# Engine orders of a hybrid mixer layer: halo copies in two halves, PSUM copies ahead of sigmoids, five side banks, single LayerNorm steps, x squared in place, residual rows loaded from ScalarE's queue

### What does this kernel compute?

```python
u = rms_norm(h, g_pre_mix)
z_pool, v_conv, g_conv, gate_a, gate_b = split(u @ w_in)          # 1024, 1024, 1024, 2048, 2048
d = mean_over_window(z_pool) - z_pool                             # windows 2, 4, 8, 16 over 4 channel groups
y_a = (einsum(d, w_grp) * pool_scale) @ w_pool_out
a = v_conv * sigmoid(g_conv)
c = causal_depthwise_conv(a, w_dw, 31 taps) + b_dw
y_b = silu(layer_norm(c, ln_g, ln_b)) @ w_conv_out
m = sigmoid(gate_a) * y_a + sigmoid(gate_b) * y_b
h = h + rms_norm(m @ w_o, g_post_mix)
u = rms_norm(h, g_pre_mlp)
h = h + rms_norm(square(relu(u @ w_up)) @ w_down, g_post_mlp)
```

### What was edited?

It changes orders, buffers and queues in the mixer; the arithmetic is the same. The convolution's halo is copied in two parts of 16 transfers, each after two of the shuffles and not all after four. ScalarE's order in a gate step is changed, and the sigmoid of C12 comes after the second copy. `pooled`, `convolved` and the later `cv` groups take five banks and not three, since the squares of x no longer use banks 6 and 7 but are written over x. The LayerNorm's statistics come two steps earlier, and its eight steps are spread one or two at a time. The gated conv output is written over the gate in SBUF and not over its bank. All 32 `next_u` stand in the w_o steps, four a step. Rows of x for the residual are issued by ScalarE, each after a square, and no longer by SyncE. In `chain`'s stretch the wait for the norm of half 0 and the first `mlp_input` come six steps later. The orders of `m_asum`, `pool` and the convolution sums in the front, and of the last sums of y in pass 1, are changed.

```diff
+    ysq = piece(8, "ysq")
...
-    XQ_AT = {("gb", 2): (0, 4), ("gb", 3): (4, 8), ("co", 1): (8, 16), ("gb", 4): (16, 20), ("gb", 5): (20, 24),
-             ("co", 2): (24, 32)}
-    NU_AT = {("gb", 6): (0, 2), ("gb", 7): (2, 5), ("co", 3): (5, 8), ("wo", 0): (8, 10), ("wo", 1): (10, 13),
-             ("wo", 2): (13, 16), ("wo", 3): (16, 19), ("wo", 4): (19, 22), ("wo", 5): (22, 25), ("wo", 6): (25, 28),
-             ("wo", 7): (28, 32)}
+    XQ_AT = {("gb", 2): (0, 6), ("gb", 3): (6, 12), ("gb", 4): (12, 16), ("gb", 5): (16, 21), ("gb", 6): (21, 27),
+             ("gb", 7): (27, 32)}
+    NU_AT = {("wo", 0): (0, 4), ("wo", 1): (4, 8), ("wo", 2): (8, 12), ("wo", 3): (12, 16), ("wo", 4): (16, 20),
+             ("wo", 5): (20, 24), ("wo", 6): (24, 28), ("wo", 7): (28, 32)}
+
+    LN_AT = {("ga", 5): (0,), ("ga", 6): (1, 2), ("ga", 7): (3, 4), ("gb", 0): (6,)}
+    LN_PO = {(0, 4): 5, (1, 3): 7}
...
             def side_bank(step, by):
 
-                i = 3 * (1 - side[0]) + side[1] % 3
+                o = 3 * (1 - side[0])
+                i = (o, o + 1, o + 2, 6, 7)[side[1] % 5]
                 side[1] += 1
...
             def conv_ready(s, j):
-                if j == 0:
-                    if s == 0:
-                        e.wait_ge(am_in, 256)
-                    else:
-                        e.wait_ge(dve_done, T.at("dve", "ahalo", s))
+                if s == 0 and j % 4 == 0:
+                    e.wait_ge(am_in[j // 4], 256)
+                if s == 1 and j == 0:
...
-                    if s == 1 and at == 3:
+                    if s == 1 and at == 4:
                         h_norm(0, 0)
...
-                        if (kind, t) == ("ga", 6):
+                        if (kind, t) == ("ga", 4):
                             ln_sums(s)
...
-                    if s == 0 and (kind, t) == ("co", 2):
+                    if s == 0 and (kind, t) == ("co", 3):
...
+            def row_x(n):
+                e.dma_start(out=rowX[n % 5], in_=x_d[n % 16][:, cols(0, n // 16)]).then_inc(rowX_in[n % 5], 16)
...
                                 h_square(0, n_hq)
+                                if n_hq + 5 < 32:
+                                    row_x(n_hq + 5)
                                 n_hq += 1
...
                 def x_square(i):
                     h, k = i // 16, i % 16
                     e.wait_ge(xs_in[k // 4], 16 * (h + 1))
-                    if i >= 2:
-                        e.wait_ge(dve_done, T.at("dve", "a1", (i - 2) // 16, (i - 2) % 16))
-                    e.activation(out=banks[6 + i % 2], in_=xs[:, k, :], func=AF.Square).then_inc(
+                    e.activation(out=xs[:, k, :], in_=xs[:, k, :], func=AF.Square).then_inc(
                         act_done, T.up("act", "q1", h, k))
 
                 pend = None
@@ -970,15 +979,17 @@
                         q = (kind, s, t)
                         gate_copy(q, 0)
                         if pend is not None:
-                            gate_end(pend)
+                            gate(pend, "C21", bank_of("C21", *pend))
                         if kind == "ga" and t in (5, 6):
                             grp_evict(s, t - 3)
                         gate_copy(q, 1)
+                        if pend is not None:
+                            gate(pend, "C12", gq_of(pend, 1))
+                        gate_copy(q, 2)
                         gate(q, "C11", gq_of(q, 0))
-                        gate_copy(q, 2)
                         gate(q, "C22", gq_of(q, 2))
                         pend = q
-                        if (kind, t) == ("ga", 7):
+                        if (kind, t) == ("ga", 5):
                             ln_root(s)
...
-                        if (kind, t) == ("gb", 6):
+                        if (kind, t) == ("co", 3):
...
+                            e.activation(out=ysq if (oc, h) == (15, 1) else bk, in_=bk, func=AF.Square).then_inc(
+                                act_done, T.up("act", "yq", s, h, oc))
...
-                    e.tensor_tensor(out=bk, in0=bk, in1=gs[j // 2 % 2][:, j % 2, h, :], op=ALU.mult).then_inc(
-                        dve_done, T.up("dve", "ybg", s, h, j))
+                    part = gs[j // 2 % 2][:, j % 2, h, :]
+                    e.tensor_tensor(out=part, in0=bk, in1=part, op=ALU.mult).then_inc(dve_done, T.up("dve", "yb", s, h, j))
...
-                    e.wait_ge(dve_done, T.at("dve", "ybg", s, h, j))
-                    add(at, bank_of("yb", s, h, j), at, "m", s, h, j)
-                    T.value[("dve", "yb", s, h, j)] = T.now.get("dve", 1)
+                    e.wait_ge(dve_done, T.at("dve", "yb", s, h, j))
+                    add(at, gs[j // 2 % 2][:, j % 2, h, :], at, "m", s, h, j)
...
-                    add(xacc[h], banks[6 + i % 2], xacc[h], "a1", h, k)
+                    add(xacc[h], xs[:, k, :], xacc[h], "a1", h, k)
...
-                        if (kind, t) == ("ga", 6):
+                        if (kind, t) == ("ga", 4):
                             ln_stats()
-                        if (kind, t) == ("ga", 7):
-                            ln_norm(0)
-                            ln_norm(1)
-                        if kind == "gb" and t < 2:
-                            for i in range(4 * t + 4 - 2 * t, 6 + 2 * t):
+                        if (kind, t) in LN_AT:
+                            for i in LN_AT[kind, t]:
                                 ln_norm(i)
                     elif kind == "cv":
...
-                        if t == 0:
-                            ln_norm(2)
-                            ln_norm(3)
+                            if (t, n) in LN_PO:
+                                ln_norm(LN_PO[t, n])
...
+            def front_end(s, sum_c, sum_q, pool):
+                pool(2)
+                pool(3)
+                for n in range(4):
+                    sum_c(n)
+                    sum_q(n)
+                if s == 1:
+                    for which in range(3):
+                        m_asum("u", 1, which, 0)
+                        m_asum("u", 1, which, 1)
+                pool(4)
+                pool(5)
+                for n in range(4, 8):
+                    sum_c(n)
+                    sum_q(n)
+                m_sums(("ga", s, 0))
+                e.wait_ge(mm_done, T.at("mm", "z", s, 7, 1))
+                m_asum("u", s, 3, 0)
+                m_asum("u", s, 3, 1)
 
             steps = room_steps(0)
             glu, pool, sum_c, sum_q = steps[:4]
@@ -1742,23 +1766,8 @@
             pool(1)
             for j in range(2, 8):
                 glu(j)
-            for j in range(2):
-                pool(2 + j)
-                for n in (2 * j, 2 * j + 1):
-                    sum_c(n)
-                    sum_q(n)
-            pool(4)
-            pool(5)
-            for which in range(3):
-                m_asum("u", 0, which, 0)
-                m_asum("u", 0, which, 1)
-            for n in range(4, 8):
-                sum_c(n)
-                sum_q(n)
-            e.wait_ge(mm_done, T.at("mm", "z", 0, 7, 1))
-            m_asum("u", 0, 3, 0)
-            m_asum("u", 0, 3, 1)
-            m_sums(("ga", 0, 0))
+                m_asum("u", 0, (j - 2) // 2, j % 2)
+            front_end(0, sum_c, sum_q, pool)
             mixer(0, steps)
...
-            e.wait_ge(act_done, T.at("act", "NH", 0, 0))
             for c in range(20, 34):
-                if c == 29:
+                if c == 27:
                     glu(4)
                     glu(5)
+                if c == 26:
+                    e.wait_ge(act_done, T.at("act", "NH", 0, 0))
                 chain(0, c, 2)
-                mlp_input(0, 0, c - 20, u2s[:, c - 20, :])
-            for k in range(14, 16):
+                if c >= 26:
+                    mlp_input(0, 0, c - 26, u2s[:, c - 26, :])
+            for k in range(8, 16):
                 mlp_input(0, 0, k, u2s[:, k, :])
...
+            for o in range(4):
+                y_stat(("wo", 1, 6), o)
...
-                if s == 0 and c + 5 < 32:
-                    row_x(c + 5)
...
-            for i in range(4):
-                shuffle_a(0, i)
-            for p in range(4):
-                for q in range(4):
-                    e.dma_start(out=aq[32 * p:32 * p + 32, :, q, 4:8], in_=halo_m[32 * q:32 * q + 32, :, p, :]).then_inc(
-                        am_in, 16)
+            def halo(i):
+                e.wait_ge(dve_done, T.at("dve", "glu", 0, 4 * i + 3))
+                for p in range(4):
+                    for q in range(4):
+                        e.dma_start(out=aq[32 * p:32 * p + 32, 4 * i:4 * i + 4, q, 4:8],
+                                    in_=halo_m[32 * q:32 * q + 32, 4 * i:4 * i + 4, p, :]).then_inc(am_in[i], 16)
+
+            shuffle_a(0, 0)
+            shuffle_a(0, 1)
+            halo(0)
+            shuffle_a(0, 2)
+            shuffle_a(0, 3)
+            halo(1)
...
-                        e.wait_ge(act_done, T.at("act", "q1", 0, 4 * g + 3))
```

(46 more changed lines are left out.)

### What does the profiler show before the change?

One profiled execution on the slowest core, in us unless ns is written; L12 is line 12 of the kernel. 1 busy time (PEld: TensorE's weight loads), 2 busy tenths in 40 slices (PEclk: granted clock), 3 DMA queues, 4 the chain that ended last, 5 costly groups with the idle time before them and its releaser, 6 DMA issues.

```text
span 3106.3 us, 42289 instructions; the slowest of 8 cores (3071.8 to 3106.3 us)
## 1 busy us (share of the span) xinstructions
PE 2875.6 (93%) x13843; PEld 1342.8 (43%) x13884; DVE 1703.9 (55%) x2502; ACT 1074.8 (35%) x1889; POOL 123.7 (4%) x237
## 2 busy tenths in 40 slices
PE   5988989799796999998999999999999999789997
PEld 2444434344343444443444444444444444234446
DVE  6327355576646554455667544333336667565647
ACT  3123442233333442223655555555411113111133
POOL 0000000000000000000000000000000000000000
PEclk9989999899898999999999999999999999899998
DMA  6655547468794644464898667666756665995674
GB/s 165 111 94 100 98 83 160 98 122 168 181 223 84 119 82 84 80 150 84 180 207 198 133 138 175 130 131 133 151 118 136 138 149 111 193 209 98 143 156 163
DMA packets 186884, 425.07 MB, mean 137 GB/s; under 512 B 19376, under 2 KB 113840, under 8 KB 156976
## 3 DMA queue, kind: packets, MB, share of 16 engines
q0 software_dynamic: 33552, 245.91, 46.5%
q1 hardware_dynamic: 116256, 142.89, 15.6%
q10 hardware_dynamic: 36864, 33.57, 3.2%
HBM read 588.47 MB, written 71.30 MB: 212 GB/s over the span
## 4 chain that ended last, share of the span: by engine, by line
PE 75%; DVE 8%; DMA 7%; issue 4%; SPq 3%; ACT 2%; DVEq 0%; ACTq 0%; POOLq 0%
PE pb L666 41%; PE pb L477 16%; PE pb L369 5%; PE pb L361 5%; PE pb L747 3%; PE pb L675 2%; DMA out<-rowH 2%; SPq L1984 1%; DMA rowX<-x 1%; DMA rowH<-h_keep 1%; DVE pt L1188 1%; DMA u_keep<-u2s 1%; PE pb L425 1%; PE pb L381 1%; DVE xacc L1188 1%
## 5 line engine op out<-in xcount | busy, mean ns | idle before, releaser
L666 PE MATMUL pb<-rawH,wslot 128*128 128x512 f16 x1952 | 446.0, 381 | 13.4 <-DVE yacc L1188 8.0
L1064 ACT ACTIVATE qp<-pb 128x512 f32<-128x512 f32 x342 | 202.8, 593 | 672.1 <-PE pb L666 659.7
L666 PE MATMUL pb<-rawU,wslot 128*128 128x512 f16 x1696 | 384.2, 379 | 0.0
L1188 DVE TENSOR_TENSOR qp<-qp,pb 128x512 f32<-128x512 f32 x192 | 131.9, 687 | 390.5 <-ACT qp L1064 242.6
L666 PEld LDWEIGHTS pb<-rawH,wslot 128*128 128x128 f16 x1952 | 191.8, 98 | 249.2 <-issue 24.1
L369 PE MATMUL pb<-u,tile 128*128 128x512 f16 x1344 | 294.4, 381 | 0.0
L477 PE MATMUL pb<-u,tile 128*128 128x512 f16 x1024 | 241.7, 387 | 20.9 <-ACT gq L926 9.2
L666 PEld LDWEIGHTS pb<-rawU,wslot 128*128 128x128 f16 x1696 | 165.9, 98 | 200.1 <-issue 0.2
L1188 DVE TENSOR_TENSOR gq<-gq,pb 128x512 f32<-128x512 f32 x96 | 66.0, 687 | 276.5 <-ACT gq L926 142.5
L1188 DVE TENSOR_TENSOR f<-f,pb 128x512 f32<-128x512 f32 x185 | 126.7, 685 | 135.7 <-PE pb L666 91.9
L369 PEld LDWEIGHTS pb<-u,tile 128*128 128x128 f16 x1344 | 131.5, 98 | 159.2 <-issue 4.8
(11 more groups left out here) (224 smaller groups left out, 3715.5 us busy)
## 6 DMA issues: line engine op xcount, KB each, us to landing
wslot<-w_up POOLq DMA_DIRECT2D x64, 1024.0 KB, 9.2
tile<-w_in POOLq DMA_DIRECT2D x56, 1024.0 KB, 10.7
wslot<-w_dn POOLq DMA_DIRECT2D x56, 1024.0 KB, 9.2
hid_keep<-st ACTq DMA_DIRECT2D x256, 128.0 KB, 6.1
tile<-w_cv POOLq DMA_DIRECT2D x16, 1152.0 KB, 9.6
tile<-w_o POOLq DMA_DIRECT2D x16, 1024.0 KB, 10.8
rawH<-hid_keep SPq DMA_DIRECT2D x16, 1024.0 KB, 21.6
rawU<-hid_keep SPq DMA_DIRECT2D x16, 1024.0 KB, 18.3
```

The costliest lines, as they stand in the source:

```text
L666: inst = e.matmul(bk, lhsT=wslots[n % 3][:, blk, k, :], rhs=rhs[:, k, :], start=(start and k == 0), stop=(k == 7), skip_group_check=not start)
L1064: e.activation(out=qp[at % 6], in_=banks[3 * (n % 2) + src], func=AF.Copy).then_inc(act_done, T.up("act", "r%d" % (i + 1), n))
L1188: return e.tensor_tensor(out=out, in0=a, in1=b, op=ALU.add).then_inc(dve_done, T.up("dve", *step))
```

### How long did it take before?

| what | before |
|---|---|
| median of 3 runs | 3132.16 us (3099.76 to 3527.15) |
| the profiled execution: time / span | 3107.8 us / 3106.3 us |
| cores: span, mean granted clock | 3071.8 to 3106.3 us, 0.969 to 0.976 |
| PE / DVE / ACT busy | 2875.6 / 1703.9 / 1074.8 us |
| 0 to 100 us: PE busy, granted clock | 64.40 us, 0.91 |
| 200 to 300 us | 84.29 us, 0.88 |
| 500 to 600 us | 84.25 us, 0.93 |
| 800 to 900 us | 79.33 us, 0.90 |
| 900 to 1000 us | 76.53 us, 0.88 |
| 1300 to 1400 us | 99.11 us, 1.00 |
| 1600 to 2500 us | 899.80 us, 1.00 |
| PE waits for the sum of squares of x, of y (DVE xacc, yacc L1188) | 8.5 us once, 8.0 us once |
| DMA share, 800 to 900 us | 0.89 |
| starts of VectorE's `next_u` groups in w_o steps 1 to 4 of pass 0 | 677.78, 689.86, 701.95, 714.04 us: 12.1 us a step |

### What was predicted before the run?

TensorE was taken to bound the kernel; 61 us of its mixer waits won back, less 12 us lost in the w_o steps, left 49 us off 3107.8, about 3059 us. Predicted 3060 us, range 3025 to 3098 us.

### What happened to the run time?

New time over old: 0.9614, so faster.

| what | before | after |
|---|---|---|
| median of all runs | 3117.94 us (4 runs, 3099.76 to 3527.15) | 2993.64 us (4 runs, 2987.73 to 3368.74) |
| ratio, runs compared like with like | 1 | 0.9614, 95% interval 0.9524 to 0.9704 |
| the profiled execution: time / span | 3107.8 / 3106.3 us | 2987.7 / 2985.4 us |
| cores: mean granted clock | 0.969 to 0.976 | 0.983 to 0.986 |

A forecast was written before the change was run, and what follows sets the result against it.

The forecast's parts named there:

- the gate steps: Gate and gating steps of both mixer passes: TensorE's waits of 19.9, 18.1 and 10.9 us should give back 20 us.
- the clock: Granted clock around TensorE's waits: a little regained, about offset by waits that reappear at the next step.
- the list of waits: TensorE's waits in the two mixer passes, expected to give back 61 us in sum.
- the wait for the sum of x: TensorE's wait of 8.5 us for the sum of squares of x; with y's 8.0 us it should give 10 us.
- The halo: First convolution's halo wait of 15.0 us: 11 us back with half the halo sent after 32 shuffle transfers.
- The front of pass 1: TensorE's waits for hacc (18.4 us) and the convolution's eviction (16.5 us): 20 us of 35 back.
- this store: Store of u2 in the front of pass 1: still stands behind the waits, one reason only 20 of 35 us return.
- The queue: Front of pass 1: ScalarE issues rows of x that VectorE awaited 36.8 us from SyncE; part of the 20 us back.
- The w_o steps: Eight more rows of pass 1 loaded and scaled there: VectorE stalls at times and TensorE behind it, 12 us lost.
- The sums of x and y: TensorE's waits for the sums of squares of x and y, 8.5 and 8.0 us, should give 10 us.
- Order of sigmoids and LayerNorm: Gate and gating steps: copies ahead of sigmoids and spread LayerNorm steps, with five banks, should give back 20 us.

The follow-up runs named there:

- the x part: Kernel before with squares of x written over x at new places, later root, all next_u in w_o steps: 3093.0 to 3095.6 us, ratio 0.9928.

### Why was the prediction wrong: the returns of the gate steps and the clock?

The measured 2993.6 us lies 31 us below the range's lower end of 3025 us. The direction was right, and so was most of the list of waits; their returns were sized too small.

**The main cause of the gain** is that TensorE no longer sits idle in the gate and gating steps of the two mixer passes, and no longer runs at the lower clock afterwards. These four stretches (each pass's gate tiles up to the first conv output, and from there to w_o) gave 14.1, 33.9, 14.8 and 3.5 us, together 66 of the 108 us by which the median core's span fell; from the slowest core before to the slowest after it is 69 of 121 us. Two things made some 38 of the 66 us. Five banks in place of three: with three put back alone the kernel took 3008 to 3013 us, 20 us more, with 6 to 7 us in each of three stretches. And the squares of x written over x: that part alone, put into the kernel before, took 17.6 us off the worst stretch (163.8 to 146.2 us) and gave a ratio of 0.9928. Outside these steps the halo's earlier place gave 17 us at the first convolution. The stretch behind it, up to the first gate tile, gave 9.0 us more, which the prediction did not have: a wait of 4.9 us for ScalarE is gone there, and the granted clock of 0.89 to 0.94 became 1.00. With the halo put back it took about 51 us, 57.5 before and 48.5 now, so by these numbers about 2 us of the 9 belong to the halo; no run isolates the rest.

**The gate steps, put at 20 us of 49, and the wait for the sum of x: the step that failed.** I listed waits of 19.9, 18.1 and 10.9 us and counted on two fifths of them, without a row for the discount. Of the 48.9 us 1.9 is left. With the sum of x, 8.5 us, some 55 us of listed waits went, and some 8 us of others came (among them 3.5 us for weights of the convolution and 3.2 us for sums of weight blocks); the idle time of the four stretches fell from 57.2 to 10.1 us on the median core. There was no second bottleneck of that size behind them: VectorE was busy 88.6 of 164 us and ScalarE 46.8 us in the worst stretch. Mostly their order held TensorE, not their load: for two banks handed to and fro, ScalarE waited 37.5 us for VectorE's sums of x before, once 14.69 us in a row, with the copy that TensorE needed behind it in ScalarE's order. What the trace did offer was pass 1, which ran the same matmuls from the first conv output to w_o in 131.3 us, without the statistics of x, where pass 0 took 163.8 us. I did not make that comparison. Its 32.5 us are a ceiling for the x part and not its price: the x part alone gave 17.6 us put in and 18.6 us taken out.

**The clock, put at nothing.** I wrote that a little regained clock would be offset by new waits. In the four stretches 20.3 of 66 us are busy time that vanished without any matmul less, and over the whole span about 25 of 121 us. The granted clock was 0.93 to 1.00 in these stretches and is 1.00 in all of them now; before, it read 0.72 in the 10 us with a wait of 4.75 us and 0.61 in 10 us that lay mostly in a wait of 8.48 us, which is a mix of the two levels, 2.4 and 1.2 GHz. So such waits had a second price in the matmuls behind them, over the four stretches near half of the idle time. The Trainium skill describes this in "TensorE: Matmul & The Clock Gate", section "HAM oscillation — how this bites in real kernels", for a kernel whose bursts of matmuls wait for DMA: the waits between the bursts let the clock drop, and the next burst starts cold. The 0.88 in the fully busy 10 us after the wait of 8.48 us agrees with it. Not every wait has this second price: with three banks the stretch from the first conv output to w_o of pass 0 had 6.2 us of idle time in three waits of at most 2.7 us, and TensorE was busy 129.9 us against 129.7 now, at a granted clock of 1.00.

**The halo, put at 11 us: the mechanism was right and the size too small.** The first convolution starts 17.2 us earlier. With the halo sent in one piece again it started 18 us later; the whole kernel lost about 11 us by its runs, which spread by as much.

**The front of pass 1, put at 20 us: net 7.9 us on the median core, 21.6 us between the slowest.** My row was that of the slowest core. There the wait for the sum of h squared was 18.4 us; on the seven others it was 7.0 to 15.5 us. It is gone, but the convolution's wait behind it grew from 16.5 to 22.9 us. Its eviction by ScalarE waits for a sum of VectorE, and VectorE stood still for the two stores of the MLP input ahead of it, 17.9 and 24.3 us, 16.0 and 22.9 us before. The prediction had named this store as what stays. The queue itself was worth what I gave it: with the rows of x issued by SyncE again this stretch took 19.8 us more. That is about 12 us above the kernel before, so something else in the changed stretch costs time, and which order it is stays open. The Trainium skill says in "DMA: Bandwidth & Descriptors", section "Rules for kernel authors", that spreading transfers over issuing engines brings no bandwidth and only saves issue time. The traces agree as far as they go: a row takes 11.1 us to land with 27 of the 32 issued by ScalarE and 11.8 us with all from SyncE (medians, the rest as changed), and what was saved is the place behind 16 shuffle transfers, 11.6 us long.

**The w_o steps, put at 12 us lost: nothing on the median core, 8.5 us on the slowest.** This stretch takes 97.6 us before and after on the median core. VectorE does stall for the rows, 16.7 us on the slowest core against 4.3 before, and on that core the stretch took 106.1 us; on one other of the eight it took 107.4 us. The cost I named is that of single cores, and the metric is one.

**The sums of x and y, put at 10 us of 16.5.** The wait for the last sum of y fell from 8.0 to 1.3 us, and that of 8.5 us for the sum of x is gone, so some 15 us came; this term too was sized too small.

**Order of sigmoids and LayerNorm.** I had named both among the causes. With ScalarE's old order alone the stretches grew by 5 us, with the old LayerNorm places by nothing. Each was tested with five banks in place; with three they may matter more. About 9 us of the 33.9, some 5 us of each of the other two large stretches and the 3.5 us, 23 of the 66 us in all, are not assigned to one part. One part that was not tested is the gated conv output, now written over the gate in SBUF: it made each of VectorE's 64 sums into m 417 ns long in place of 681 and frees the bank one operation earlier. The 6.2 us of the MLP are not explained either; the cores there spread by more. That part is not quite as busy as I wrote: the slowest core was idle 61 of its 1657 us before and 53 of 1648 us now.

### What carries over to other kernels?

Where the bottleneck engine waits on engines that are half idle, count the listed waits nearly in full (here 55 of 57 us went and 8 us of others came), and add what the clock loses after the long ones, here 20 us on 47 us of idle time; discount only where a row shows what would come to wait next. Look for a second stage of the same kernel that runs the same matmuls without the suspected work: the difference is an upper mark for its cost, here 32.5 us, of which 18 were its own. Take the terms from one core or from the median, and say which. A small statistic that passes between two in-order engines through one or two buffers puts everything behind it in lock step; writing it over its input in SBUF cost ScalarE 613 ns a square in place of 601 and freed the banks as well.

### What did the runs show of the hardware?

The same stretch of matmuls repeats to 0.1 us on eight cores (129.8 to 129.9 us) once TensorE neither waits nor leaves the full clock. With waits it spread over 3 us (162.3 to 165.3), and the clock made the difference: on six cores the idle time was 25.7 to 25.9 us, but TensorE was busy 136.4 to 136.6 us at a granted clock of 0.95 on three of them and 139.5 to 139.6 us at 0.93 on the others. With the squares of x in banks again (and three side banks) the idle time there was 16.1 us on six cores, and TensorE was busy 131.9 to 132.0 us at 0.99 on three, 135.2 to 136.0 us at 0.96 or 0.97 on the others. The same waits thus cost one core 3 to 4 us more than another.

Writing the square over its own fp32 input in SBUF cost ScalarE about what writing it to a bank did: 613 and 601 ns in the median.

```profile
L973 ACT ACTIVATE xs<-xs x32: 612/613/614, 471.0 to 561.1; 128x512 f32<-128x512 f32 x32
L964 ACT ACTIVATE pb<-xs x32: 579/601/602, 512.4 to 605.8; 128x512 f32<-128x512 f32 x32
```

VectorE's sum of two 128x512 operands took 417 ns with both in SBUF as fp16, and 681 ns with one of them in a bank as fp32.
